# Gate projection and last projection as one program, with the first token tile fetched in two parts

### What does this kernel compute?

```python
gl = jax.nn.gelu(y)
y = gl * jax.nn.sigmoid(gl @ w_glu + b_glu)
y = y * jax.nn.silu(z)
x = x + y @ w_out
return _rmsnorm(x, final_norm)
```

### Which lines change?

The two programs become one, `close_stage`. The buffers of the last projection are laid into the memory of `gh` and `gl` once these are used up (`placed`), and its second PSUM buffer is the one of the even gate tiles.

- Gate tiles 0 and 1 are both computed block by block as the blocks arrive; tiles 2 to 7 follow chunk by chunk.
- `raw` and `z` have two buffers each; `z` shares its two with `yb`. The first loads of `z` wait for the last blocks.
- On ACT, the split of gate weights n+2 stands behind the sigmoids of tile n; on DVE the gate's two factors and the gate are multiplied chunk by chunk.
- Seven eighths of token tile 0 (channels of gate tiles 0 to 6) are loaded once tile 6 is stored, those of token tile 1 once PE has ended the gate; the last eighth of both is taken from `sg` in SBUF (`late_hi`, `late_lo`). The remaining eight token tiles are loaded whole.
- There is no barrier between the gate and the last projection.

The core of the diff (`v_load`, `w_split`, `w_rest`, `store`, `tile_hi`, `tile_lo` do what the lines of the same purpose did before):

```diff
+def close_stage(nc, w_d, bias_d, y_scratch, z_scratch, mid, w2_d, res, gain, dest, d_stored):
...
+        base = at = -(-nc.sbuf_base // 32) * 32
+        m.sb("gates", [P, 2 * KT * TOK])
...
+        gh = placed("gh", [P, KT, TOK], F32R)
+        gl = placed("gl", [P, KT, TOK], F32R)
+        at = base
+        xr, s, hn = (placed(n, [P, 2, D]) for n in ("x", "sum", "hn"))
+        junk, g = placed("junk", [P, D]), placed("gain", [P, D])
+        assert at <= base + 4 * (KT - 1) * TOK
+        at = base + 4 * KT * TOK
+        yt1 = placed("yt1", [P, KT, P])
+        yh1, yl1 = (placed(n, [P, KT, P], F32R) for n in ("yh1", "yl1"))
+        assert at <= base + 4 * (2 * KT - 1) * TOK
+        yb = m.sb("y", [P, 2, TOK])
+        z = [yb[:, b] for b in range(2)]
+        raw = m.sb("raw", [P, 2, KT, P])
         wh = m.sb("wh", [P, 2, KT, P], F32R)
         wl = m.sb("wl", [P, 2, KT, P], F32R)
+        nraw = m.sb("nraw", [P, D])
+        oh = m.sb("oh", [P, KT, D], F32R)
+        ol = m.sb("ol", [P, KT, D], F32R)
...
+        ob = (m.ps("out", [P, 2, 512])[:], pj[:, 0, 0:2])
...
+        MULS = 2 + len(CHUNKS)
+        GATED = MULS * (KT - 1) + 2
...
+        def split_count(i):
+
+            return i + 1 + min(i + 1, EARLY)
...
+            def w_load(n):
+                if n >= 2:
+                    sp.wait_ge(w_lo, n - 1)
+                sp.dma_start(raw[:, n % 2], w_d[n]).then_inc(raw_in[n % 2], 16)
...
+            def z_load(n):
+                if n >= 2:
+                    sp.wait_ge(mul, MULS * (n - 2) + 2)
+                else:
+                    sp.wait_ge(lo_, KT - 1 + n)
+                sp.dma_start(z[n % 2], z_scratch[n]).then_inc(z_in[n % 2], 16)
+
...
+            w_load(0)
+            v_load(0)
+            w_load(1)
+            v_load(1)
+            sp.dma_start(bias[:], bias_d).then_inc(const_in, 16)
+            for b in range(2, NB):
+                v_load(b)
+            z_load(0)
+            z_load(1)
             for n in range(KT):
                 if n >= 1:
                     sp.wait_ge(next_lo, n)
+                sp.dma_start(nraw[:], w2_d[:, n]).then_inc(next_in, 16)
+                if n + 2 < KT:
+                    w_load(n + 2)
+                if n < KT - 1:
+                    store(n)
+                if n + 2 < KT:
+                    z_load(n + 2)
+            sp.wait_ge(stored, 16 * (KT - 1))
+            sp.dma_start(yt[0][:, 0:KT - 1], mid[0, :, 0:KT - 1]).then_inc(y_in[0], 16)
+            sp.wait_ge(done, ALL)
+            sp.dma_start(yt[1][:, 0:KT - 1], mid[1, :, 0:KT - 1]).then_inc(y_in[1], 16)
+            x_load(0)
+            sp.dma_start(g[:], gain).then_inc(gain_in, 16)
+            store(KT - 1)
+            x_load(1)
             sp.wait_ge(stored, 16 * KT)
...
+            def late_hi(i):
+                act.wait_ge(mul, GATED + 1)
+                act.copy(yh[i][:, KT - 1], sg[:, i * P:(i + 1) * P]).then_inc(y_hi, 1)
+                act.wait_ge(y_in[i], 16)
+                act.copy(yh[i][:, 0:KT - 1], yt[i][:, 0:KT - 1]).then_inc(y_hi, 1)
+
...
+            for n in range(KT - 1):
+                next_split(n)
+                for c in range(len(CHUNKS)):
+                    gates(n, c)
+                if n + 2 < KT:
+                    w_split(n + 2)
+            next_split(KT - 1)
+            gates(KT - 1, 0)
+            late_hi(0)
+            gates(KT - 1, 1)
+            gates(KT - 1, 2)
+            act.wait_ge(done, ALL)
+            late_hi(1)
...
+            def gated(n, c):
+                lo, cnt = CHUNKS[c]
+                dve.wait_ge(sig, 3 * n + c + 1)
+                dve.wait_ge(mul, MULS * n + 2)
+                dve.tensor_tensor(sg[:, lo:lo + cnt], sg[:, lo:lo + cnt], ge[:, lo:lo + cnt], ALU.mult).then_inc(mul, 1)
+
+            def late_lo(i):
+                dve.wait_ge(y_hi, 2 * i + 1)
+                dve.tensor_tensor(yl[i][:, KT - 1], sg[:, i * P:(i + 1) * P], f(yh[i][:, KT - 1]), ALU.subtract)\
+                   .then_inc(y_lo, 1)
+                dve.wait_ge(y_hi, 2 * i + 2)
+                dve.tensor_tensor(yl[i][:, 0:KT - 1], yt[i][:, 0:KT - 1], f(yh[i][:, 0:KT - 1]), ALU.subtract)\
+                   .then_inc(y_lo, 1)
+
...
-                dve.wait_ge(z_in, 16 * (n + 1))
                 if n == 0:
                     dve.wait_ge(lo_, KT)
                 else:
-                    dve.wait_ge(mul, 3 * n)
+                    dve.wait_ge(mul, MULS * n)
                 dve.tensor_tensor(ge[:], f(gh[:, n]), f(gl[:, n]), ALU.add).then_inc(mul, 1)
-                dve.wait_ge(sig, 3 * (n + 1))
-                dve.wait_ge(mul, 3 * n + 1)
-                dve.tensor_tensor(ge[:], ge[:], z[:], ALU.mult).then_inc(mul, 1)
-                dve.wait_ge(mul, 3 * n + 2)
-                dve.tensor_tensor(sg[:], sg[:], ge[:], ALU.mult).then_inc(mul, 1)
+                dve.wait_ge(z_in[n % 2], 16 * (n // 2 + 1))
+                dve.wait_ge(mul, MULS * n + 1)
+                dve.tensor_tensor(ge[:], ge[:], z[n % 2], ALU.mult).then_inc(mul, 1)
+                for c in range(len(CHUNKS)):
+                    gated(n, c)
+                    if n == KT - 1 and c == 0:
+                        late_lo(0)
+                if n + 2 < KT:
+                    w_rest(n + 2)
+            late_lo(1)
...
-            pe.wait_ge(w_lo, 1)
             for k in range(KT):
                 pe.wait_ge(lo_, k + 1)
-                for c in range(len(CHUNKS)):
-                    product(0, c, k)
-            for n in range(1, KT):
+                for n in range(2):
+                    if k == 0:
+                        pe.wait_ge(w_lo, n + 1)
+                    for c in range(len(CHUNKS)):
+                        product(n, c, k)
+            for n in range(2, KT):
                 pe.wait_ge(w_lo, n + 1)
                 for c in range(len(CHUNKS)):
-                    if n >= 2:
-                        pe.wait_ge(sig, 3 * (n - 2) + c + 1)
+                    pe.wait_ge(sig, 3 * (n - 2) + c + 1)
                     for k in range(KT):
                         product(n, c, k)
+            for i in range(TILES):
+                pe.wait_ge(y_lo, split_count(i))
+                if i == 1:
+                    pe.wait_ge(sig, 3 * (KT - 1))
+                if i >= 2:
+                    pe.wait_ge(added, i - 1)
+                for k in range(KT):
+                    if i == 0:
+                        pe.wait_ge(next_lo, k + 1)
+                    for h in range(2):
+                        cols = slice(512 * h, 512 * h + 512)
+                        last = split_products(pe, ob[i % 2][:, h], (yh[i % 2][:, k], yl[i % 2][:, k]),
+                                              (oh[:, k, cols], ol[:, k, cols]), k == 0, k == KT - 1)
+                last.then_inc(summed, 1)
...
-        with ExitStack() as held:
-            w_out2 = tuple(held.enter_context(nc.sbuf_tensor(n, [P, KT, D], F32R)) for n in ("w_out2_hi", "w_out2_lo"))
-            glu_stage(nc, a["w_glu"], a["b_glu"], ys_scratch, z_scratch, y2_scratch, a["w_out2"], w_out2)
-            out_stage(nc, "final", y2_scratch, None, x1_scratch, a["final_norm"], None, y_out, None, w_out2,
-                      out_stored)
+        close_stage(nc, a["w_glu"], a["b_glu"], ys_scratch, z_scratch, y2_scratch, a["w_out2"], x1_scratch,
+                    a["final_norm"], y_out, out_stored)
```

More of the change, by code:

```diff
@@ L1732, in _, with placed @@
                 last.then_inc(y_done, 1)
-def glu_stage(nc, w_d, bias_d, y_scratch, z_scratch, dest, next_w, next_hl):
+def close_stage(nc, w_d, bias_d, y_scratch, z_scratch, mid, w2_d, res, gain, dest, d_stored):
+    EARLY = 2
+    ALL = 3 * KT
     with ExitStack() as ctx:
[L1740 to L1746, removed]
+        m = Mem(nc, ctx, "close")
+        base = at = -(-nc.sbuf_base // 32) * 32
+        m.sb("gates", [P, 2 * KT * TOK])
+        def placed(name, shape, dt=F32):
+            nonlocal at
+            tile = nc.alloc_sbuf_tensor_at(f"close_{name}", shape, dt, offset=at)
+            at += 4 * math.prod(shape[1:])
+            return tile
+        gh = placed("gh", [P, KT, TOK], F32R)
[11 more added lines that the diff above has]
+        raw = m.sb("raw", [P, 2, KT, P])
@@ L1783, in _ @@
+            for b in range(2):
+                sp.wait_ge(d_stored[b], 16 * TILES // 2)
         @block.scalar
@@ L1795, in _ @@
-            act.wait_ge(const_in, 16)
[L1796 to L1806, removed]
+                act.copy(wh[:, n % 2], raw[:, n % 2]).then_inc(w_hi, 1)
@@ new lines, in gates, with next_split @@
+            def gates(n, c):
+                lo, cnt = CHUNKS[c]
+                act.wait_ge(done, 3 * n + c + 1)
+                if n >= 1:
+                    act.wait_ge(stored, 16 * n)
+                act.activation(sg[:, lo:lo + cnt], pj[:, n % 2, c, 0:cnt], ACT.Sigmoid, bias=bias[:, n:n + 1])\
+                   .then_inc(sig, 1)
+            def next_split(n):
+                act.wait_ge(next_in, 16 * (n + 1))
```

(18 more changed lines are left out.)

97 lines of the change are left out of this document (68 added, 29 removed).

### What did one profiled run look like?

How to read it: one execution, slowest core, us unless ns; L and a number is a source line. 1 busy time by engine, 2 the same in 40 slices (tenths; PEclk the granted TensorE clock), 3 DMA queues, 4 the chain that set the end, 5 groups by cost and what they waited for, 6 DMA issues and landing times. The chain is left out here.

```text
span 2435.4 us, 36279 instructions
## 1 busy us (share of the span) xinstructions
PE 2219.4 (91%) x13738; PEld 1850.8 (76%) x13738; DVE 1108.6 (46%) x2358; ACT 796.8 (33%) x2038; POOL 886.6 (36%) x1326
## 2 busy tenths in 40 slices
PE   4999999999999999999999959979699996859798
PEld 3788888888888888888888848858588775747687
DVE  6233343344434444433343424453345799844433
ACT  4233333333333333333333332232333311242221
POOL 0776666666666666651121103220011111501200
PEclk6999999999999999999999989989899998879899
DMA  4122322222223222222322157855455454944433
GB/s 160 48 59 83 92 91 87 81 81 84 89 85 95 92 83 81 81 90 59 88 60 79 33 185 259 280 201 173 186 163 171 150 179 140 275 155 156 138 128 121
DMA packets 150314, 300.77 MB, mean 123 GB/s; under 512 B 33408, under 2 KB 89472, under 8 KB 146816
## 3 DMA queue, kind: packets, MB, share of 16 engines
q1 hardware_dynamic: 150144, 298.48, 38.6%
HBM read 179.18 MB, written 87.79 MB: 110 GB/s over the span
## 5 line engine op out<-in xcount | busy, mean ns | idle before, releaser
L886 PE MATMUL att_pj<-hT_hi,att_wh 128*128 128x512 f32 (+1 forms) x1728 | 616.8, 357 | 9.7 <-DVE att_wl L732 7.7
L886 PE MATMUL att_pj<-hT_hi,att_wl 128*128 128x512 f32 (+1 forms) x1728 | 616.4, 357 | 0.0
L886 PE MATMUL att_pj<-hT_lo,att_wh 128*128 128x512 f32 (+1 forms) x1728 | 615.3, 356 | 0.0
L630 POOL TENSOR_TENSOR att_sw<-att_sw,att_rope 128x1280 f32<-128x1280 f32 x48 | 200.0, 4167 | 544.3 <-DMA att_sw<-att_t 544.1
L886 PEld LDWEIGHTS att_pj<-hT_hi,att_wh 128*128 128x128 f32 x1728 | 327.4, 189 | 59.7 <-DVE att_wl L732 9.7
L886 PEld LDWEIGHTS att_pj<-hT_lo,att_wh 128*128 128x128 f32 x1728 | 327.3, 189 | 45.1
L886 PEld LDWEIGHTS att_pj<-hT_hi,att_wl 128*128 128x128 f32 x1728 | 327.1, 189 | 43.5
L654 ACT ACTIVATE att_pr<-att_pr,att_stats 128x128 f32<-128x128 f32 (+2 forms) x480 | 213.1, 448 | 271.6 <-DVE att_stats L746 271.6
L692 ACT COPY att_t<-att_pj 128x512 f32<-128x512 f32 (+1 forms) x216 | 107.8, 507 | 319.4 <-PE att_pj L886 319.4
L609 POOL TENSOR_TENSOR att_prod<-att_power,att_ab 128x128 f32<-128x128 f32 x416 | 161.4, 419 | 8.4
L732 DVE TENSOR_TENSOR att_wl<-att_raw,att_wh 128x1024 fp32r<-128x1024 f32 x72 | 92.4, 1283 | 148.5 <-ACT att_wh L643 148.5
(11 more groups left out here) (252 smaller groups left out, 4052.8 us busy)
## 6 DMA issues: line engine op xcount, KB each, us to landing
att_raw<-in_w_att_dram SPq DMA_DIRECT2D x72, 512.0 KB, 3.5
att_sw<-att_t SPq DMA_DIRECT2D x192, 160.0 KB, 3.8
o_scratch<-att_o SPq DMA_DIRECT2D x24, 640.0 KB, 5.6
comb_o<-o_scratch SPq DMA_DIRECT2D x24, 640.0 KB, 6.4
placed_f<-att_place SPq DMA_DIRECT2D x8, 1024.0 KB, 4.4
e_scratch<-att_place SPq DMA_DIRECT2D x8, 1024.0 KB, 4.5
comb_fpre<-placed_f SPq DMA_DIRECT2D x16, 512.0 KB, 5.9
f_scratch<-comb_ft SPq DMA_DIRECT2D x16, 512.0 KB, 3.6
```

The source lines that it names most:

```text
L630: pool.tensor_tensor(sw[:], sw[:], rope[:, 1], ALU.mult).then_inc(sin_done, 1)
L886: last = pe.matmul(pj[:, c % 3, 0:n], w[:, which, kt], h[:, kt, lo:lo + n], start=(r == 0), stop=(r == CHUNK_MMS - 1))
```

### How fast was the old version?

| | us |
|---|---|
| median of 3 runs (2435.55 to 2439.59) | 2436.84 |
| profiled execution, its own time | 2437.28 |
| span of the profiled execution | 2435.4 |
| PE busy | 2219.4 (91%) |
| DVE busy | 1108.6 (46%) |
| ACT busy | 796.8 (33%) |
| POOL busy | 886.6 (36%) |

### Did it help?

Faster: a run takes 1.4% less time than it did.

The changed kernel takes 2402.9 us, median of 4 runs (2399.65 to 2404.72), against 2436.2 (4 runs) for the kernel before: ratio 0.9863, 95% interval 0.9847 to 0.9878. Predicted were 2403.5 (2399 to 2413). The profiled execution took 2403.15, its span is 2401.3.

A forecast was written before the change was run, and what follows sets the result against it. TensorE's waits from 2157 to 2321 us and the low clock after long gaps were taken as the bound; gains 3.6 (up to tile 2) + 12.05 + 18.3 = 33.95 from 2437.28 gave 2403.3, predicted 2403.5, range 2399 to 2413.

The forecast's parts named there:

- Arrival: Activation blocks loading and splitting: block 7 ready at 2187.1 against 2186.98, cost 0.1 us, bounds -0.4 and +1.9.
- Wait before tile 2: Chain of loads, splits and sigmoids after block 7: tile 2 starts at 2198.6 instead of 2204.26, 5.7 us gained.
- Clock of tile 2: First products of gate tile 2 run slow after PE's idle gap of 8 us: 2.1 us lost.
- rival of a clock low through the arrival: PE stays slow while blocks arrive, ends at 2207, 8.4 us of the gain go: 2412 us; chance 0.07.
- Tiles 2 to 7: Six gate tiles run without gaps at full clock: 82.8 us instead of 94.85, gain 12.05 us.
- Seam: From last gate product to last projection: token tile 0 ready 0.3 us late, bounds 0 and 3; gain 18.3 us.
- the fetch is not hidden: At the seam, slower store and fetch plus GpSimd's turn make PE wait 4 to 5 us: 2408 us; chance 0.09.
- The slower rival: Denser program kept at lower clock until the end of tile 7: 37 us slower, 2474 us; chance 0.03.

The follow-up runs named there:

- e2: Changed kernel with only gate tile 0 computed on the arriving blocks, tile 1 behind it: 2408.62 us, ratio 0.9886 to the kernel before.
- e9: e6's kernel with only gate tile 0 on the arriving blocks, tile 1 whole behind them: 2405.23 us, ratio 0.9865 to the kernel before.
- e10: e2's kernel run again, now in the same group as the unedited changed kernel: 2404.01 us, ratio 0.9866 to the kernel before.
- e7: Changed kernel with one gate tile on the arriving blocks and nine idle products per block that read only gate weights: 2406.55 us, one run.
- e5: Changed kernel with 33 idle TensorE products added in the gap before tile 2: 2406.56 us, ratio 0.9881 to the kernel before.
- e3: Kernel before, with the next gate weights' load issued ahead of the tile's store in SP's queue, still one buffer: 2423.27 us, ratio 0.9942.
- e1: Changed kernel with both first token tiles loaded whole after the store of gate tile 7, no barrier: 2414.49 us, ratio 0.991 to the kernel before.
- e11: Changed kernel unedited, run again as yardstick beside e9 and e10: 2402.98 us, ratio 0.9857 to the kernel before.
- e6: Changed kernel with weights 2, 3 and first last-weight rows loaded during arrival, table load early, sigmoids, weights, stores ahead of rows: 2394.88 us, ratio 0.9834.
- e4: Changed kernel with gate weights 2 and the first rows of the last weights loaded during the arrival: 2404.57 us, ratio 0.9866 to the kernel before.

### Why was the prediction right, point by point?

The sum of the steps was 33.95 us; the profiled pair differs by 2437.28 - 2403.15 = 34.1. The mechanism came as forecast, but that the total agrees so closely is luck: two errors of 2 us cancelled.

- *Arrival: predicted 0.1 later, measured 2.3* (42.8 against 40.5 from the start). This is the mis-sized term, just beyond its bound of 1.9. The second weight load between the blocks, for which I had set that bound, costs only 0.3 to 0.6 (e2, e9, e10: 40.8 to 41.1). The rest comes with the denser products (e7 has it too, with one tile and products added): against e2, the split of block 3 on DVE ends 0.4 us later from the start (2167.60 - 2144.48 = 23.1), block 5 lands 5.2 us behind it (2172.79) in place of 4.3, with a packet of instructions in its load (last section), and the remaining splits add the rest. I had taken the durations of the earlier trace rows as fixed.
- *The start of the program: not in the sum, 2.0 us earlier.* It varies by 7 us from run to run, and here it hid the first error by chance.
- *Wait before tile 2: predicted 11.5 us behind block 7, measured 11.7* (2187.25 to 2198.95). The chain is the one named: `z`, rows of the last weights (issued 0.4 us behind block 7; landing in 5.1, between the 4.4 taken and the 6.1 kept as bound), split, table load, three sigmoids, weights (6.2 against 6.6 taken).
- *Clock of tile 2: predicted 2.1, measured 2.0* (ten products from 2198.95 to 2203.30, 4.35 us, at 0.23 each 2.3); e5 takes the same 2 us away by filling the gap. The rival of a clock low through the arrival fell: 0.94 was granted over it, 0.97 from 2157 on.
- *Tiles 2 to 7: predicted 82.8, measured 82.75* (84.75 from first start to out, less 2.0). e3 showed what the 12 us had been: the place of one load in SP's queue. The prediction had credited the two raw buffers; e3 closes the gaps with one.
- *Seam: predicted 0.3 us late, measured 0.5 early,* so no wait. GpSimd's subtraction did hold VectorE's product: 2.41 us for 512 columns that take 0.68 alone, over 0.5 us after GpSimd's 2.40 had ended (2280.92 against 2280.37). The Trainium skill (SBUF — State Buffer, "Who interferes with whom") has this as an exclusive lock for operations of just these kinds, and the trace agrees. The 0.8 us come from the last rows, issued at 2271.83 and split from 2276.84: 5.0 us, not 6.1. The rival "the fetch is not hidden" is close by: e5 makes it true.
- *The slower rival* (low clock to the end of tile 7) fell with the 79.00 us at 1.00.

By experiment the 32.1 us divide so: 13.1 for the queue's order (e3), 13.9 for the fetch in two parts (e1), and the rest, 5.1, is what lies between these two kernels. The join without a barrier stands out there: PE's wait at the seam is 16.5 us in e3 and 10.5 in e1. It was not tried by itself, so its share is argued, not shown. The second tile on the arriving blocks is worth 0 (e10 beside e11) until the chain ahead of tile 2 is mended (8.6 in e6 against e9).

### What carries over to other kernels?

Before adding a buffer or joining two programs, look at which load stands behind which wait in the issuing queue: one reordered load was 13 of 32 us. Hidden work pays only up to the next chain; a step that "earned nothing" should be tried again when that chain is shorter. Compare traces from the start of the changed program, since what lies ahead of it can vary by as much as the term in question.

### What did the runs show of the hardware?

- ScalarE's and VectorE's splits of a block grow when TensorE runs more products beside them: mean 2.56 and 2.50 us with 9 products per block (e2), 2.64 and 2.63 with 18, half of which read nothing that is being split (e7). All profiles agree: 2.53 to 2.57 and 2.50 to 2.53 in the five with 9 products, 2.64 to 2.67 and 2.61 to 2.64 in the eight with 18. Why is open.
- The load of block 5 lands 4.2 to 4.3 us after the split of block 3 in e2, e9 and e10, and 4.8 to 5.6 in the eight profiles with 18 products per block. In each of these eight one packet of the queue that the profile calls `q8 instruction` (16 KB) falls into this load, 24.1 to 25.8 us after the start; with 9 products per block it comes at 38.1 to 39.9, when no block is being loaded. In all 13 profiles it comes when 57 to 66 products of the gate have begun, so it follows TensorE's progress. Of the 78 loads of blocks 2 to 7 in these profiles, the eight with such a packet in them take 4.7 to 5.5 us from issue to landing, the other 70 take 3.6 to 4.4. No run moved the packet alone, so that it is what delays the load is likely, not shown.
- The gate program's start varied by 7 us (2142.28 to 2149.27) over 13 profiled runs with the same instructions ahead of it, and by 5.0 us among e1 to e4, which ran on one chip; where those come from was not looked into.
